# Gate projections of a decoder step by seven block products with sums on GpSimd, and a reordered final norm

## The chip, the cores and the metric

The kernel runs on one core of a Trainium2 chip. The metric is the device time in microseconds. Engines in the views are PE (TensorE; PEld its weight loads), DVE (VectorE), ACT (ScalarE), POOL (GpSimd) and SP (SyncE, which issues most DMAs).

## The reference

One step of a decoder layer in float32: 528 prompt tokens (16 meta tokens and 512) and 64 sample tokens (8 sequences of 8), 592 token columns in all. What matters here:

- `h = rms_norm(x)`, then one projection `z = h @ w_in`, whose last 2 x 1024 columns are the gates: `gate_a`, `gate_b`.
- Two attention branches: one on a latent cache (`mla`), one on the keys that an indexer picks: the best 256 of 4096 cached keys per sample token, the best 128 per prompt token.
- `x + (sigmoid(gate_a) * (mla_o @ w_br_a) + sigmoid(gate_b) * (dsa_o @ w_br_b)) @ w_o`.
- `x + ffn(rms_norm(x))`, and a final norm: `y = x * rsqrt(mean(x*x) + eps) * g` for each token.

## The kernel before

Every engine has its own order of instructions, written out by hand; semaphores (`sem`, `tick`, `upto`) join them. Tokens are five tiles of rows (four of 128 and one of 80), or 592 columns where features lie on the partitions. `hT` holds the normed input transposed: 8 blocks of 128 features x 592 columns.

**Units.** The input projection is a list `units`, walked by `pe_unit`, `act_unit` and `dve_unit`: `qi`, `sm`, `cq`, `uq`, ..., `qb`, `kb`, `vb` (five tiles each), at last the 16 gate tiles `gt`. Each gate tile is 128 gate features x 592 tokens: TensorE multiplies 8 feature blocks for 376 columns into one PSUM bank and for 216 into another (float32: two instructions per product), ScalarE takes the sigmoid from PSUM, SP stores the tile in HBM (`scratch["gates"]`). Before the tiles 2, 3, 4 and 8 `pe_own_index` puts in some indexer products. The gates' weights come in four pieces, `g0` to `g3`.

**Beside the gates** VectorE has an order of its own. It ends the picks (`pick`: MAX8, FIND_INDEX8, MATCH_REPLACE8 over 2056 scores; the last step is `picks_done`). `find_rows` (L1305 to L1348) then turns picked keys into rows of the paged cache, with operations on 64 partitions x 256 columns, all in SBUF. `dve_own_masks` follows: it takes a product out of PSUM (`fold_out`, which the latent stage's first transposes wait for) and finds two masks by rounds of MAX8 and MATCH_REPLACE8. After that `dve_latent` waits for the gates (`phase_a_done`) and clears a tile by a memset, `zeroed` (L1468).

**The latent stage** starts behind the gates. TensorE transposes cached latent rows (L803), ScalarE copies them out of PSUM, and TensorE multiplies (L1087, L1115). For the first sequence ScalarE copies out two blocks of rows, waits for `zeroed`, spreads the rotary queries into the cleared tile (`spread`, L1210) and goes on with the copies; TensorE's second dots and what follows wait for these. GpSimd starts its queue of gathers (L1985 keys and values, L987 latent rows) after `phase_a_done`; VectorE scores gathered keys (L1957, L1960), five of which can be in flight.

**The FFN** computes its up products already as seven block products with added sums: GpSimd sums weight blocks (`sum_weights`, L2582 to L2588, 512 columns each), VectorE joins products from PSUM (L2669).

**The end.** The down product runs in four quarters of 256 output features (`NY`); each is seven products (`late_product`), joined by VectorE, transposed by TensorE and added to `x2`. In the last quarter the fourth product is the last one (`add(q, 4, 21, ...)`, L2770). Ahead of it in VectorE's order stand: the product of 896 finished columns of tiles 0 to 2 with the norm weights `g_row` (L2828), and `norm_out` for tiles 3 and 4. After it come 128 columns of tiles 0 to 2: `add_last(4, ...)`, squares (ScalarE, L2485), roots, and for each tile a reciprocal, 128 columns (L2841) and 896 columns (L2843) scaled by VectorE. SP stores each tile at `y_ready`.

## Time and profile before

| | us |
|---|---|
| runs | 1588.12, 1586.64, 1584.26; median 1586.64 |
| profiled execution | 1590.6, its span 1588.8 |
| busy TensorE / VectorE / ScalarE / GpSimd | 1512.6 / 978.7 / 433.1 / 430.4 |
| mean granted TensorE clock | 0.978 |
| chain that ended last | PE 79%, issue 8%, DVE 6%, DMA 3%, ACT 2%, POOL 1% |

Times in the views are microseconds from the start of the span. An instruction that waits shows its idle time and the releaser in brackets; an instruction that is held after it started shows a longer duration. `x64` is a count of like instructions merged into one row; a float32 product is two of them.

### The profile page before, as it was taken

What the parts mean: (1) busy time and instruction counts of PE and PEld (TensorE: products, weight loads), DVE (VectorE), ACT (ScalarE), POOL (GpSimd) and SP (SyncE); (2) the same over time, 40 slices, a digit from 0 to 9 for tenths busy, and PEclk for the clock granted to TensorE, in tenths of its full rate; (3) what the DMA queues carried; (4) which work ended last, traced back from release to release, by engine and by line L of the source; (5) the groups of instructions that cost most, each with busy time, mean ns of one, the idle gap of its engine ahead of it and who ended that gap; (6) DMA issues with size and microseconds to landing.
All of it is one profiled execution on the core that took longest, in us unless ns stands there. A gap on an engine that the chain in (4) does not pass through costs nothing.

```text
span 1588.8 us, 22098 instructions
## 1 busy us (share of the span) xinstructions
PE 1512.6 (95%) x8569; PEld 979.2 (62%) x8569; DVE 978.7 (62%) x1744; ACT 433.1 (27%) x1151; POOL 430.4 (27%) x420
## 2 busy tenths in 40 slices
PE   5999999999999979999988999999999999999996
PEld 3554455344677746666564666745777777777774
DVE  3436799999999297887747745313545445484223
ACT  2131323001111345545457645011111212110002
POOL 1100000001000477667457761020333333300000
PEclk9989998999999999999999999999999999999998
DMA  6531033024330578878877872530212222142201
GB/s 172 200 120 64 12 108 126 28 81 192 121 136 39 210 227 316 282 277 329 249 235 206 306 223 75 203 110 0 78 58 77 80 80 80 50 136 73 78 0 60
DMA packets 93509, 218.40 MB, mean 137 GB/s; under 512 B 13274, under 2 KB 48878, under 8 KB 89422
## 3 DMA queue, kind: packets, MB, share of 16 engines
q0 software_dynamic: 26864, 116.66, 21.3%
q1 hardware_dynamic: 66542, 100.33, 19.3%
q8 instruction: 69, 1.13, 0.3%
q14 instruction: 34, 0.28, 0.1%
HBM read 199.99 MB, written 16.84 MB: 136 GB/s over the span
## 4 chain that ended last, share of the span: by engine, by line
PE 79%; issue 8%; DVE 6%; DMA 3%; ACT 2%; POOL 1%; SPq 0%; DVEq 0%; POOLq 0%; ACTq 0%
PE PS L2283 19%; PE PS L684 13%; PE PS L2364 10%; PE PS L2215 4%; PE PS L803 4%; PE PS L1153 4%; PE PS L1087 3%; PE PS L705 2%; PE PS L1747 2%; PE PS L735 2%; PE PS L2190 2%; PE PS L1629 2%; PE PS L1729 1%; PE PS L3021 1%; PE PS L837 1%
## 5 line engine op out<-in xcount | busy, mean ns | idle before, releaser
L2283 PE MATMUL PS<-mem 128*128 128x296 f32 x1232 | 309.5, 412 | 0.6 <-DVE mem L2669 0.6
L2283 PEld LDWEIGHTS PS<-mem 128*128 128x128 f32 x1232 | 231.7, 189 | 75.9 <-issue 1.2
L684 PE MATMUL PS<-mem 128*128 128x512 f32 (+3 forms) x580 | 235.7, 562 | 0.0
L1985 POOL DMA_INDIRECT mem<-in_cache_dsa_k,mem x128 | 138.5, 1082 | 146.0 <-issue 135.0
L684 PEld LDWEIGHTS PS<-mem 128*128 128x128 f32 (+1 forms) x580 | 101.0, 187 | 121.1 <-issue 120.9
L2364 PE MATMUL PS<-mem 128*128 128x296 f32 x616 | 155.9, 412 | 0.7 <-issue 0.7
L1985 POOL DMA_INDIRECT mem<-in_cache_dsa_v,mem x128 | 124.3, 971 | 74.2 <-PE PS L1729 36.7
L2364 PEld LDWEIGHTS PS<-mem 128*128 128x128 f32 x616 | 115.6, 189 | 38.0 <-issue 1.1
L735 PE MATMUL PS<-mem 128*128 128x216 f32 (+1 forms) x512 | 129.0, 412 | 0.0
L2669 DVE TENSOR_TENSOR mem<-mem,PS 128x296 f32<-128x296 f32 x88 | 40.6, 462 | 138.3 <-PE PS L2283 137.1
L735 PEld LDWEIGHTS PS<-mem 128*128 128x128 f32 x512 | 94.9, 189 | 33.8 <-ACT mem L531 0.7
L2582 POOL TENSOR_TENSOR mem<-mem 128x512 f32<-128x512 f32 x22 | 28.4, 1290 | 312.5 <-PE PS L2283 235.1
L803 PE MATMUL PS<-mem 128*128 128x128 f32 (+1 forms) x714 | 96.1, 291 | 13.2 <-ACT mem L813 7.0
L813 ACT COPY mem<-PS 128x512 f32<-128x512 f32 (+1 forms) x192 | 93.7, 600 | 50.0 <-PE PS L803 48.9
L1957 DVE TENSOR_TENSOR mem<-mem 128x1024 f32<-128x1024 f32 x64 | 78.5, 1226 | 44.3 <-DMA mem<-in_cache_dsa_k,mem 27.7
L803 PEld LDWEIGHTS PS<-mem 128*128 128x128 f32 (+1 forms) x714 | 83.4, 149 | 29.1 <-issue 9.9
L1960 DVE TENSOR_REDUCE mem<-mem 128x16 f32<-128x1024 f32 x64 | 78.2, 1222 | 2.2
L1291 DVE MAX8 mem<-mem 128x8 f32<-128x2056 f32 x32 | 73.7, 2304 | 0.9
L1293 DVE FIND_INDEX8 mem<-mem 128x8 uint32<-128x2056 f32 x32 | 73.4, 2294 | 0.0
L1295 DVE MATCH_REPLACE8 mem<-mem 128x2056 f32<-128x2056 f32 x32 | 73.1, 2284 | 0.0
L2215 PE MATMUL PS<-mem 128*128 128x512 f32 (+1 forms) x160 | 69.5, 592 | 0.0
L1087 PE MATMUL PS<-mem 128*64 128x512 f32 x256 | 64.0, 610 | 0.0
(357 smaller groups left out, 2041.2 us busy)
## 6 DMA issues: line engine op xcount, KB each, us to landing
mem<-in_w_in SPq DMA_DIRECT2D x10, 2048.0 KB, 8.2
mem<-in_w_ffn_g SPq DMA_DIRECT2D x11, 1024.0 KB, 5.4
mem<-in_w_ffn_u SPq DMA_DIRECT2D x11, 1024.0 KB, 5.4
mem<-in_w_ffn_d SPq DMA_DIRECT2D x8, 1408.0 KB, 9.1
tmp_gates<-mem SPq DMA_DIRECT2D x16, 296.0 KB, 2.1
mem<-tmp_gates SPq DMA_DIRECT2D x16, 296.0 KB, 4.3
mem<-in_w_o SPq DMA_DIRECT2D x2, 2048.0 KB, 10.5
mem<-in_x_prompt SPq DMA_DIRECT2D x6, 512.0 KB, 12.3
```

What stands on the lines that cost most here:

```text
L684: ins = pe.matmul(PS[0:n, b[bank], out_at:out_at + width], left[:, k, cols], w[:, k, at:at + width], start=k == 0, stop=k == k_range - 1)
L735: ins = pe.matmul(PS[:, bank, 0:c.stop - c.start], w_view(name)[:, k, at:at + 128], hT[:, k, c], start=k == 0, stop=k == KD - 1)
L803: ins = pe.transpose(bank[0:w, n, 0:k], src, ident[0:k, 0:k])
L813: act.copy(dst, src).then_inc(sem("sturn_out"), tick("sturn_out", key))
L1087: ins = pe.matmul(PS[64 * u:64 * u + 64, k % 2, :], q2[f], latT(("c", b, k, u, f)), start=f == 0, stop=False, skip_group_check=True)
L1291: link(dve.max(top, pick_scores))
L1957: dve.tensor_tensor(k, k, q_tok2.unsqueeze(1).to_broadcast([128, 2, 512]), ALU.mult).then_inc(sem("k_used"), tick("k_used", q))
L1960: dve.tensor_reduce(dots_k[:, :, 2 * q:2 * q + 2].rearrange("p h t -> p t h"), rows[:, q % 5, :].rearrange("p (t h d) -> p t h d", t=2, h= ...
L1985: gp.indirect_dma_start(rows[:, q % 5, 512 * f:512 * f + 512], None, pool_rows, bass.IndirectOffsetOnAxis(ap=kq_no[:, 2 * q + f:2 * q + f ...
L2215: ins = pe.matmul(PS[0:TW[m], 4 + 2 * (m % 2) + n, :], o_mixT[:, k, token_cols(m)], w_out[:, n, k, :], start=k == 0, stop=k == KD - 1)
L2283: ins = pe.matmul(PS[:, ffn_bank(mat, i), 0:HT], left[:, k, :], right[:, k, :], start=i in (1, 5, 6) and k == 0, stop=i in (2, 3, 4) and k ...
L2364: ins = pe.matmul(PS[:, late_bank(q, i), 0:HT], left[:, p, :], right[:, p, :], start=i in (1, 3, 6) and p == 0, stop=i in (2, 4, 5) and p ...
```

## The change

Gate tiles are taken in pairs (`NG` = 8 units `gt`). A pair is a product of a 2 x 2 block matrix of weights (4 feature blocks x 128 gates each) with a 2 x 2 block matrix of `hT` (4 feature blocks x 296 columns each), computed with seven block products instead of eight. GpSimd makes the sums of token blocks once (`gp_token_sum`, four of 1184 columns), the sums of weight blocks per pair (`gp_gate_sum`, four of 512, one pair ahead) and five joins of 296 columns per pair (`gp_gate_join`). ScalarE copies products out of PSUM for them (`keep`), and TensorE puts three of the products on top of what a bank holds. Sigmoids are taken from PSUM or from the joined sums. GpSimd's load of the first rotary rows (`gp_kpe_load(gp, 0)`) comes behind the third pair.

At the end, 768 columns (`DONE`) of every tile are squared by ScalarE and multiplied by the norm weights by GpSimd (`y_gained`) once the third quarter is added; the last 256 columns are squared and scaled per tile. VectorE's `add(q, 4, 21, ...)` comes before the scaling of tiles 3 and 4; the first 768 columns of tiles 3, 4 and 1 are scaled by ScalarE (`scaled`), of tiles 0 and 2 by VectorE. The last fourth product is split after three steps instead of five.

```diff
-        units += [("gt", i) for i in range(len(gate_tiles))]
+        NG = len(gate_tiles) // 2
+        units += [("gt", i) for i in range(NG)]
...
+        def gp_token_sum(gp, i):
+            h11, h12, h21, h22 = h_blocks
+            if i == 1:
...
+            out, one, other = {1: (g_t1, h12, h11), 2: (g_t2, h22, g_t1), 3: (g_t3, h22, h12), 4: (h12, h21, g_t2)}[i]
+            gp.tensor_tensor(out, one, other, ALU.subtract).then_inc(sem("t_summed"), tick("t_summed", i))
+        def gp_gate_sum(gp, g, i):
+            w, at = w_view(f"g{g // 2}"), 256 * (g % 2)
+            w11, w12 = w[:, 0:4, at:at + 128], w[:, 4:8, at:at + 128]
+            w21, w22 = w[:, 0:4, at + 128:at + 256], w[:, 4:8, at + 128:at + 256]
+            s2, s3, s4 = gate_sums[g % 2]
...
+            out, one, other, op = {3: (s3, w11, w21, ALU.subtract), 1: (w21, w21, w22, ALU.add),
+                                   2: (s2, w21, w11, ALU.subtract), 4: (s4, w12, s2, ALU.subtract)}[i]
+            gp.tensor_tensor(out, one, other, op).then_inc(sem("g_summed"), tick("g_summed", g, i))
+        def gp_gate_join(gp, g, key, kept_no, out, one, other):
+            gp.wait_ge(sem("gate_kept"), upto("gate_kept", g, kept_no))
+            gp.tensor_tensor(out, one, other, ALU.add).then_inc(sem("gate_joined"), tick("gate_joined", g, key))
+        def gp_gates(gp, g):
+            gp_gate_join(gp, g, 6, 6, g_six, g_six, g_one)
+            if g + 1 < NG:
+                gp_gate_sum(gp, g + 1, 3)
+                gp_gate_sum(gp, g + 1, 1)
+            gp_gate_join(gp, g, 7, 7, g_seven, g_seven, g_one)
+            gp.wait_ge(sem("gate_joined"), upto("gate_joined", g, 7))
+            gp_gate_join(gp, g, 22, 5, g_seven, g_seven, g_five)
+            if g + 1 < NG:
+                gp_gate_sum(gp, g + 1, 2)
+                gp_gate_sum(gp, g + 1, 4)
+            gp_gate_join(gp, g, 21, 4, g_four, g_four, g_one)
+            gp_gate_join(gp, g, 12, 3, g_three, g_three, g_six)
...
-                act.activation(gate_out[:, m % 2, 0:UP_A], PS[:, b[0], 0:UP_A], ACT.Sigmoid)
+        def gate_bank(g, i):
+            return PS[:, banks["gt", g][{1: 0, 2: 0, 6: 1, 7: 1, 4: 1, 5: 2, 3: 2}[i]], 0:HT]
+        def act_gates(act, g):
+            def keep(i, dst):
+                act.wait_ge(sem("product"), upto("product", "gt", g, i))
+                act.copy(dst, gate_bank(g, i)).then_inc(sem("gate_kept"), tick("gate_kept", g, i))
+            def second(slot, src, last_of_pair=False):
                 for to, at in SECOND:
-                    ins = act.activation(gate_out[:, m % 2, to], PS[:, b[1], at], ACT.Sigmoid)
-                ins.then_inc(sem("unit_act"), tick("unit_act", *u))
+                    ins = act.activation(gate_out[:, slot, to], src[:, at], ACT.Sigmoid)
+                if last_of_pair:
+                    ins.then_inc(sem("unit_act"), tick("unit_act", "gt", g))
...
+            keep(1, g_one)
+            if g:
+                act.wait_ge(sem("gate_joined"), upto("gate_joined", g - 1, 12))
+            keep(6, g_six)
+            act_own_index(act, 2 * g + 1)
+            if g:
+                act.wait_ge(sem("gate_joined"), upto("gate_joined", g - 1, 22))
+            keep(5, g_five)
...
+            keep(7, g_seven)
+            act.wait_ge(sem("product"), upto("product", "gt", g, 2))
+            if g:
+                act.wait_ge(sem("gates_stored0"), upto("gates_stored0", g - 1))
+            act.activation(gate_out[:, 0, 0:HT], gate_bank(g, 2), ACT.Sigmoid).then_inc(
+                sem("gate_kept"), tick("gate_kept", g, 2))
+            act.wait_ge(sem("gate_joined"), upto("gate_joined", g, 22))
+            if g:
+                act.wait_ge(sem("gates_stored1"), upto("gates_stored1", g - 1))
+            second(1, g_seven)
+            keep(4, g_four)
+            act.wait_ge(sem("gate_joined"), upto("gate_joined", g, 21))
+            act.activation(gate_out[:, 1, 0:HT], g_four, ACT.Sigmoid).then_inc(
+                sem("gate_kept"), tick("gate_kept", g, 21))
+            keep(3, g_three)
+            act.wait_ge(sem("gate_joined"), upto("gate_joined", g, 12))
+            second(0, g_three, True)
...
+        def pe_gates(pe, g):
+            name, at = f"g{g // 2}", 256 * (g % 2)
+            w = w_view(name)
+            pe.wait_ge(sem(f"w_{name}_in"), upto(f"w_{name}_in", name))
+            w11, w12 = w[:, 0:4, at:at + 128], w[:, 4:8, at:at + 128]
+            w21, w22 = w[:, 0:4, at + 128:at + 256], w[:, 4:8, at + 128:at + 256]
+            h11, h12, h21, h22 = h_blocks
+            s2, s3, s4 = gate_sums[g % 2]
+            for i, left, right in ((1, w11, h11), (6, s2, g_t2), (5, w21, g_t1), (7, s3, g_t3), (2, w12, h21),
+                                   (4, w22, h12), (3, s4, h22)):
+                if i in (1, 6, 5):
+                    j = {1: 0, 6: 1, 5: 2}[i]
+                    v = before["gt", g][j]
...
+                else:
+                    pe.wait_ge(sem("gate_kept"), upto("gate_kept", g, {7: 6, 2: 1, 4: 7, 3: 5}[i]))
+                if i in (6, 5, 7, 3):
+                    pe.wait_ge(sem("g_summed"), upto("g_summed", g, {6: 2, 5: 1, 7: 3, 3: 4}[i]))
+                if g == 0 and i in (6, 5, 7, 4):
+                    pe.wait_ge(sem("t_summed"), upto("t_summed", {6: 2, 5: 1, 7: 3, 4: 4}[i]))
+                for k in range(4):
+                    ins = pe.matmul(gate_bank(g, i), left[:, k, :], right[:, k, :], start=i in (1, 6, 5) and k == 0,
+                                    stop=i in (2, 4, 3) and k == 3, skip_group_check=True)
+                ins.then_inc(sem("product"), tick("product", "gt", g, i))
+                if i == 6:
+                    pe_own_index(pe, 2 * g + 1)
...
+            for g in range(NG):
+                for slot in (1, 0):
+                    j, ft = gate_tiles[2 * g + slot]
+                    if slot:
+                        sp.wait_ge(sem("gate_kept"), upto("gate_kept", g, 21))
+                    else:
+                        sp.wait_ge(sem("unit_act"), upto("unit_act", "gt", g))
+                    sp.dma_start(scratch["gates"][:, j, ft, :], gate_out[:, slot, :]).then_inc(
+                        sem(f"gates_stored{slot}"), tick(f"gates_stored{slot}", g, by=16))
+                if g in (1, 3):
+                    load_w(sp, f"g{g // 2 + 2}")
...
-            late_product(pe, q, 4, range(0, 5))
+            late_product(pe, q, 4, range(0, 3))
             pe.wait_ge(sem("y_summed"), upto("y_summed", q, 22))
             turn_last(1, (3, 4), 0, 2)
-            late_product(pe, q, 4, range(5, NPAIR))
+            late_product(pe, q, 4, range(3, NPAIR))
...
+            for m in range(NTILE):
+                act.wait_ge(sem("y_added"), upto("y_added", NY - 2, min(m // 2, 2)))
+                if m:
+                    act.wait_ge(sem("y_squared"), upto("y_squared", m - 1, 0))
+                act.activation(y_junk[0:TW[m], 0:DONE], x2[0:TW[m], m, 0:DONE], ACT.Square,
+                               accum_out=small[0:TW[m], 16 + m:17 + m]).then_inc(
                     sem("y_squared"), tick("y_squared", m, 0))
+            def rest_squared(m):
+                act.activation(rest_junk[0:TW[m], m], x2[0:TW[m], m, DONE:D], ACT.Square,
+                               accum_out=small[0:TW[m], m:m + 1]).then_inc(
+                    sem("y_squared"), tick("y_squared", m))
+            def scaled(m):
+                act.wait_ge(sem("y_inverse"), upto("y_inverse", m))
+                act.wait_ge(sem("y_gained"), upto("y_gained", m))
+                act.activation(x2[0:TW[m], m, 0:DONE], y_gained[m][0:TW[m]], ACT.Copy,
+                               scale=small[0:TW[m], 8 + m:9 + m]).then_inc(sem("y_scaled"), tick("y_scaled", m))
             for m in (3, 4):
                 act.wait_ge(sem("y_added"), upto("y_added", NY - 1, m - 1))
...
+                rest_squared(m)
+            for m in (3, 4):
                 root(act, m, "y")
-            act.wait_ge(sem("y_added"), upto("y_added", NY - 1, 4))
+            for m in (3, 4):
+                scaled(m)
             for m in range(3):
...
+                act.wait_ge(sem("y_added"), upto("y_added", NY - 1, 4 + m))
+                rest_squared(m)
             for m in range(3):
                 root(act, m, "y")
+            scaled(1)
...
-            def norm_out(m):
-                mean(dve, m, "y")
+            def rest_mean(m):
+                r = slice(0, TW[m])
+                dve.wait_ge(sem("y_squared"), upto("y_squared", m))
+                dve.tensor_scalar(small[r, m:m + 1], small[r, m:m + 1], 1.0 / D, small[r, 16 + m:17 + m], ALU.mult,
+                                  ALU.add).then_inc(sem("y_mean"), tick("y_mean", m))
+            def invert(m):
+                r = slice(0, TW[m])
                 dve.wait_ge(sem("y_root"), upto("y_root", m))
-                link(dve.reciprocal(small[0:TW[m], 8 + m:9 + m], small[0:TW[m], 8 + m:9 + m]))
-                x = x2[0:TW[m], m, :]
-                dve.scalar_tensor_tensor(out=x, in0=x, scalar=small[0:TW[m], 8 + m:9 + m], in1=g_row[0:TW[m]],
-                                         op0=ALU.mult, op1=ALU.mult).then_inc(
+                dve.reciprocal(small[r, 8 + m:9 + m], small[r, 8 + m:9 + m]).then_inc(
+                    sem("y_inverse"), tick("y_inverse", m))
+            def rest_out(m):
+                r = slice(0, TW[m])
+                dve.wait_ge(sem("y_inverse"), upto("y_inverse", m))
+                dve.scalar_tensor_tensor(out=x2[r, m, DONE:D], in0=x2[r, m, DONE:D], scalar=small[r, 8 + m:9 + m],
+                                         in1=g_row[r, DONE:D], op0=ALU.mult, op1=ALU.mult).then_inc(
                     sem("y_ready"), tick("y_ready", m))
...
+                else:
+                    for m in range(NTILE):
+                        r = slice(0, TW[m])
+                        dve.wait_ge(sem("y_squared"), upto("y_squared", m, 0))
+                        dve.tensor_scalar(small[r, 16 + m:17 + m], small[r, 16 + m:17 + m], 1.0 / D, EPS, ALU.mult,
+                                          ALU.add)
                 new = yT[:, 1, HT:NCOL]
                 add(q, 7, 7, new, first, bank(7))
                 dve.wait_ge(sem("y_summed"), upto("y_summed", q, 7))
...
-                    for m in range(3):
-                        dve.wait_ge(sem("y_squared"), upto("y_squared", m, 0))
-                        dve.tensor_scalar(small[:, 16 + m:17 + m], small[:, 16 + m:17 + m], 1.0 / D, EPS, ALU.mult, ALU.add)
-                        link(dve.tensor_tensor(x2[:, m, 0:896], x2[:, m, 0:896], g_row[:, 0:896], ALU.mult))
                     for m in (3, 4):
-                        norm_out(m)
+                        rest_mean(m)
+                    for m in (3, 4):
+                        invert(m)
                 add(q, 4, 21, yT[:, 1, 0:HT], first, bank(4))
+            dve.wait_ge(sem("g_row_in"), upto("g_row_in"))
+            for m in (3, 4):
+                rest_out(m)
             at = D - 128
-            add_last(4, x2[:, 0:3, at:D], PS[:, 1, 0:384].rearrange("p (a n) -> p a n", a=3))
+            dve.wait_ge(sem("y_turned"), upto("y_turned", NY - 1, 3))
             for m in range(3):
-                dve.wait_ge(sem("y_squared"), upto("y_squared", m))
-                dve.tensor_scalar(small[:, m:m + 1], small[:, m:m + 1], 1.0 / D, small[:, 16 + m:17 + m], ALU.mult,
-                                  ALU.add).then_inc(sem("y_mean"), tick("y_mean", m))
+                dve.tensor_tensor(x2[:, m, at:D], x2[:, m, at:D], PS[:, 1, 128 * m:128 * m + 128], ALU.add).then_inc(
+                    sem("y_added"), tick("y_added", NY - 1, 4 + m))
             for m in range(3):
-                dve.wait_ge(sem("y_root"), upto("y_root", m))
-                link(dve.reciprocal(small[:, 8 + m:9 + m], small[:, 8 + m:9 + m]))
-                dve.scalar_tensor_tensor(out=x2[:, m, at:D], in0=x2[:, m, at:D], scalar=small[:, 8 + m:9 + m],
-                                         in1=g_row[:, at:D], op0=ALU.mult, op1=ALU.mult)
-                dve.tensor_scalar(x2[:, m, 0:at], x2[:, m, 0:at], small[:, 8 + m:9 + m], None, ALU.mult).then_inc(
-                    sem("y_ready"), tick("y_ready", m))
+                rest_mean(m)
+            for m in (1, 0, 2):
+                invert(m)
+                if m != 1:
+                    dve.wait_ge(sem("y_inverse"), upto("y_inverse", m))
+                    dve.wait_ge(sem("y_gained"), upto("y_gained", m))
+                    dve.tensor_scalar(x2[:, m, 0:DONE], y_gained[m], small[:, 8 + m:9 + m], None, ALU.mult)
+                rest_out(m)
...
+                    for i in (1, 2, 3):
+                        gp_token_sum(gp, i)
...
+                        if m == 2:
+                            for i in (3, 1, 2, 4):
+                                gp_gate_sum(gp, 0, i)
...
-            gp_kpe_load(gp, 0)
+            gp_token_sum(gp, 4)
+            for g in range(NG):
+                gp_gates(gp, g)
+                if g == 2:
+                    gp_kpe_load(gp, 0)
...
+            gp.wait_ge(sem("late_product"), upto("late_product", NY - 2, 4))
+            for m in range(NTILE):
+                gp.wait_ge(sem("y_added"), upto("y_added", NY - 2, min(m // 2, 2)))
+                gp.tensor_tensor(y_gained[m][0:TW[m]], x2[0:TW[m], m, 0:DONE], g_row[0:TW[m], 0:DONE], ALU.mult).then_inc(
+                    sem("y_gained"), tick("y_gained", m))
```

## Rows read from the trace of the kernel before

**Rows 1.** The profile's page, part 1: busy time (share of the span) and instructions.

```profile
PE 1512.6 (95%) x8569; PEld 979.2 (62%) x8569; DVE 978.7 (62%) x1744; ACT 433.1 (27%) x1151; POOL 430.4 (27%) x420
```

**Rows 2.** Timeline, TensorE, gate stage: start us, duration us, engine, line, operation, count.

```profile
395.80 16.13 PE L735 MATMUL PS<-mem 128*128 128x376 f32 x64
529.31 4.87 PE L803 MATMUL PS<-mem 128*128 128x128 f32 x40
```

**Rows 3.** Timeline, VectorE, from the picks to the memset; idle time and releaser in brackets.

```profile
428.63 0.28 DVE L1309 CAST mem<-mem 64x256 f32<-64x256 uint32 x1 [1.56 <-DMA mem<-mem]
461.22 0.28 DVE L1335 TENSOR_SCALAR mem<-mem 64x256 f32<-64x256 f32 x1
469.93 0.68 DVE L1439 COPY mem<-PS 128x512 f32<-128x512 f32 x1
519.60 0.29 DVE L1460 TENSOR_TENSOR mem<-mem 128x128 f32<-128x128 f32 x1
530.68 0.48 DVE L1468 MEMSET mem<- 128x512 f32 x1 [10.79 <-ACT mem L531]
```

**Rows 4.** Timeline, all engines, start of the latent stage.

```profile
532.72 0.99 POOL L1985 DMA_INDIRECT mem<-in_cache_dsa_k,mem  x1 [99.04 <-issue]
535.21 1.01 ACT L1210 COPY mem<-mem 32x64 f32<-32x64 f32 x4
543.73 1.24 PE L1087 MATMUL PS<-mem 128*64 128x512 f32 x4
556.25 1.23 DVE L1957 TENSOR_TENSOR mem<-mem 128x1024 f32<-128x1024 f32 x1 [3.81 <-DMA mem<-in_cache_dsa_k,mem]
```

**Rows 5.** Timeline, all engines, end of the kernel.

```profile
1570.51 3.17 PE L2364 MATMUL PS<-mem 128*128 128x296 f32 x12
1578.30 0.45 DVE L2770 TENSOR_TENSOR mem<-mem,PS 128x296 f32<-128x296 f32 x1
1584.06 0.68 DVE L2843 TENSOR_SCALAR mem<-mem 128x896 f32<-128x896 f32 x1
```

**Rows 6.** One line's instructions, GpSimd: count, ns min/median/max, first and last start.

```profile
L2582 POOL TENSOR_TENSOR mem<-mem x22: 1265/1274/1656, 1038.2 to 1386.3; 128x512 f32<-128x512 f32 x22
```

**Rows 7.** The same view of three VectorE lines in the FFN stage.

```profile
L2712 DVE SCALAR_TENSOR_TENSOR mem<-mem x44: 277/279/1295, 1133.1 to 1411.8; 128x64 f32<-128x64 f32 x44
L2708 DVE TENSOR_SCALAR mem<-mem x22: 300/303/1266, 1132.1 to 1409.7; 128x64 f32<-128x64 f32 x22
L2669 DVE TENSOR_TENSOR mem<-mem,PS x88: 453/462/466, 1116.8 to 1415.7; 128x296 f32<-128x296 f32 x88
```

**Rows 8.** Timeline, VectorE and GpSimd: FFN stage, then latent stage.

```profile
1133.42 0.77 DVE L2710 SCALAR_TENSOR_TENSOR mem<-mem 128x528 f32<-128x528 f32 x1
1133.66 1.66 POOL L2582 TENSOR_TENSOR mem<-mem 128x512 f32<-128x512 f32 x1 [3.49 <-PE PS L2283]
1134.11 1.29 DVE L2712 SCALAR_TENSOR_TENSOR mem<-mem 128x64 f32<-128x64 f32 x1
...
540.73 1.23 DVE L1957 TENSOR_TENSOR mem<-mem 128x1024 f32<-128x1024 f32 x1 [9.48 <-DMA mem<-tmp_q_b]
541.50 1.27 POOL L1985 DMA_INDIRECT mem<-in_cache_dsa_k,mem  x1 [0.30 <-issue]
543.08 0.95 POOL L1985 DMA_INDIRECT mem<-in_cache_dsa_k,mem  x1 [0.30 <-issue]
```

**Rows 9.** Groups by shape, VectorE, 425.95 to 469.1 us: count | busy us, mean ns | idle.

```profile
L1325 DVE TENSOR_TENSOR mem<-mem 64x256 f32<-64x256 f32 x31 | 13.0, 419 | 1.1
L1324 DVE TENSOR_SCALAR mem<-mem 64x256 f32<-64x256 f32 x31 | 10.7, 346 | 1.1
L1342 DVE TENSOR_REDUCE mem<-mem 64x1 f32<-64x256 f32 x8 | 3.3, 412 | 0.3
```

**Rows 10.** Windows: us, busy us (count) per engine, granted TensorE clock, DMA share, GB/s.

```profile
590.10:596.30 6.20, 0.00 (x0) 0.00 (x0) 5.59 (x8) 2.39 (x8) 4.79 (x5) 0.92 1.01 392
596.30:602.30 6.00, 5.98 (x29) 5.98 (x30) 4.14 (x4) 3.49 (x6) 4.78 (x5) 0.51 0.98 407
```

116 lines of the change are left out of this document (74 added, 42 removed).

## The prediction

> **What bounds the kernel now.** I read the share of busy time first: TensorE is busy for 95% of a span of 1588.8 us [rows 1]. That is an average, so each touched stage was then read in order of time.
>
> The gate stage (timeline of TensorE) runs from 395.80 to 529.31 us, where the first transposes of the latent stage stand [rows 2]. 64 instructions (two tiles of gates) take 16.13 us; eight such pairs make 129.0 of the 133.5 us, the own-index products the other 4.5. Nothing waits: TensorE sets this stage's end.
>
> Beside it VectorE works almost as long (its timeline from the end of the picks to the memset at 530.68) [rows 3]. It ends its masks at 519.60 + 0.29 = 519.89 and then waits 10.79 us for the last gate. That memset (`zeroed`) is what ScalarE waits for before it spreads the query halves (1.01 us at 535.21), and only then can TensorE go on with its second dots, at 543.73 [rows 4]. So a second chain, VectorE's, runs some 10 us behind the bound.
>
> At the end of the kernel TensorE ends its last product at 1570.51 + 3.17 = 1573.68, but VectorE adds it only at 1578.30, because norm products for finished columns and the whole of tiles 3 and 4 stand ahead of it in its order. Its last write ends at 1584.06 + 0.68 = 1584.74 [rows 5].
>
> **The gates on TensorE.** After, a pair of tiles is seven block products of four steps, two instructions each, at a mean width of 296 columns as before: 56 instructions instead of 64, 14.1 us. Eight pairs save 16.1 us, and the stage would end at 513.2. The added waits (a product goes on top of one that ScalarE has copied out, sums must be there) have 2 to 10 us each: mostly two or three products lie between a copy and the product that waits, and a sum is made one pair ahead. ScalarE's six copies and four activations per pair are some 4 us in 14. The kpe load that moves behind the third pair on GpSimd's queue is issued at about 445 and needed at 513; the weight loads keep their places in SP's queue. I cost all of these at nothing. Were that wrong by up to 15 us, the stop that the next part finds would hide it.
>
> **What GpSimd's work costs VectorE.** Per pair GpSimd gets four sums of 512 columns and five joins of 296. It is idle there now, so its own time is free: 4 x 1.27 us [rows 6] and 5 x about 0.8 is 9.1 of 14.1 us. But the trace shows the two engines shutting each other out. A tensor_scalar that takes 0.30 us is held up to 1.27, an operation with two SBUF inputs of 0.28 us up to 1.29; an add with one input in PSUM never is (453 to 466 ns) [rows 7]. In order of time: the sum at 1133.66 comes while VectorE works on two SBUF inputs and takes 1.66 us, and VectorE's next one, at 1134.11, waits until it is over. A plain tensor_tensor takes part too: the gather that GpSimd starts at 541.50 lasts 1.27 us, until VectorE's product of 540.73 is done; the next lasts 0.95 [rows 8]. So one 512-wide sum costs VectorE 0.96 to 1.02 us; I take 0.98, its 1.27 less about 0.3 that the held operation has of its own start. A join has no row. By width it is 0.74 us, with some fixed part 0.8; less 0.3, the cost is 0.45 to 0.5, and at the most that of a whole sum, 0.98. Below nothing it can't be, as added work on the other side of a lock frees nothing. I take 0.5, nearest to the width. That is 4 x 0.98 + 5 x 0.5 = 6.4 us in each 14.1.
>
> VectorE's work from 428.63 to 461.22 [rows 3], 32.6 us, is of the held kind nearly throughout: 31 pairs of tensor_scalar and tensor_tensor, all in SBUF [rows 9]. At 14.1 - 6.4 = 7.7 us of progress in 14.1 it takes 59.7 us; about a quarter of the own-index time falls here, with nothing new for GpSimd, 0.5 less: 26.6 us more than now. From 461.22 to 470.61 half of the work is reductions (8 x 0.41) [rows 3, 9], which have one input; I cost that part at half the rate, 3.5 us more. Sum 30 us. GpSimd's work lasts until about 516, so it covers all of this. The picks before 426 and the mask rounds after 470.61 are MAX8, FIND_INDEX8 and MATCH_REPLACE8 with one SBUF input; the row nearest to them is the add with one [rows 7], so I cost them at nothing.
>
> The Trainium skill, page "SBUF — State Buffer", section "Who interferes with whom", says that a VectorE instruction contends with GpSimd when it runs in a two-port mode or, against an instruction that reads SBUF, has two SBUF inputs, and that the later one then waits for the whole of the other; one with a single SBUF input outside those modes does not. The first half agrees with the rows (1.29 for 0.28 us); for the MAX8 kind no run here shows it. By that rule the picks cost nothing and the sum stays at 30 us; without it the third rival below stands open.
>
> So `zeroed`, which with no wait would come at 519.89 + 0.03 + 0.48 = 520.4, comes at 550.4. TensorE, its gates done at 513.2, reaches its place of 543.73 at 527.6 and stands still for over 20 us. After `zeroed` come four copies (1.01), one small copy and four transposes (a tenth of 4.87 us [rows 2]): 2.0 us, so the dots of 543.73 run at 552.4, 8.7 us late. Behind the wait in ScalarE's order stand the copies of the transposed rows, then the scores that VectorE reduces, then the exponent.
>
> Two corrections. After a stop TensorE runs slower: behind 6.2 us without a matmul the granted clock was 0.51 for 6.0 us, its 1.2 GHz level [rows 10], some 2.9 us lost, here added. And VectorE now waits 3.81 us for gathered keys before 556.25 [rows 4]; GpSimd starts the gathers 14 us earlier (532.72 now, about 518.5 then), so this wait goes. Lateness behind it: 8.7 + 2.9 - 3.8 = 7.8 us. From there to 596 VectorE works without a gap and GpSimd's queue behind it, so I let nothing more be won back, and past 600 TensorE is the bound again.
>
> **The end.** Squares and norm-weight products of 768 columns move to ScalarE and GpSimd, beside the last quarter's products; GpSimd's five (estimate 1.9 us each by width, from 1545) end before 1567, and all but one of VectorE's additions there have an input in PSUM. VectorE takes up the last product as it ends, 1573.74 instead of 1578.30: 4.56 us. Two small norm products fall into the wait for the transposes; squares of 256 columns instead of 128 and three single adds cost 0.3. At the very end ScalarE scales one tile and VectorE two, so the last steps stay near 3 us. Gain 4.3 us, bounds 3.5 (the adds wait for the norm products) and 4.8 (they don't).
>
> **Sum.** 7.8 - 4.3 = +3.5 us on the profiled execution's 1590.6 us (its span and 1.8 us around it). That one stood 4.0 us over the median of 1586.64, and I carry the difference to the median: 1590. With joins at 0.45 and sums at 0.96 the delay is 27.6 us and the sum +1; with joins as dear as sums VectorE ends its held part only at about 524 and the sum is near +27.
>
> **Rivals.** (1) The lock costs less: operations on 64 partitions (all of find_rows [rows 9]) may slip between GpSimd's. Below 22 us of delay the change is faster; with none TensorE keeps its 16 us, but GpSimd's first gathers come only 14.4 us earlier: -14.4 - 4.3 gives 1568. For it: no row shows a 64-partition operation beside a sum. Against: rows 7 and 8 show every two-input kind held in full. (2) Slower: the same place, VectorE's find_rows, with joins that cost 0.7 us: 7.4 us in 14.1, a delay of some 40 us, lateness 17.8 instead of 7.8: +13.5, 1600. It decides from 31.3 us of delay on, 1.3 above my sum. For it: joins come one by one, each catching a VectorE operation of its own. Against: the width. (3) The picks are held too: 28 us of them at the same rate are 23 us more, 1613. Against it the single-input add.
>
> **Chances.** What a measurement can't tell from no change is 0.3%, 4.8 us. My sum of +3.5 with its bounds lies mostly within: 0.42 for no change. Slower, where the delay passes 31 us or the picks are held: 0.36. Faster, by rival 1 in part or whole: 0.22. The range of 1571 to 1604 leaves out the full 1568 and the dearest joins and picks; the forecast's own range is 1586 to 1595.
>
> **What would show it.** Right: VectorE's tensor_scalar of 346 ns and tensor_tensor of 419 ns have means near 0.8 us; the memset of 530.68 comes at about 550 without waiting for a gate; the last gate product ends near 513; TensorE shows one idle stretch of over 20 us ahead of its second dots, ended by ScalarE; VectorE's last add follows the last product within 0.1 us. Wrong: means still near 0.35 and 0.42 us (rival 1), MAX8 slower than now (rival 3), or gate products that wait for GpSimd in every pair, so that the stage ends after 529.

## The result: 15 to 16.5 us slower, and the profile after

The changed kernel takes 1602.85 us in the median of 4 runs (1600.21 to 1605.78), the kernel before 1586.37. The ratio is 1.0094, with a 95% interval of 1.0077 to 1.011; timed a second time it is 1.0100 (1.0083 to 1.0117), 1603.45 against 1588.25 us. The profiled execution of after was its fastest, 1600.21 us with a span of 1598.1.

TensorE has less to do, as intended. The page's line of busy time, and the timeline of TensorE from the gates to the second dots (start, duration, engine, line, operation, count; in brackets the idle time before and who ended it):

```profile
PE 1495.9 (94%) x8505; PEld 968.4 (61%) x8505; DVE 1005.5 (63%) x1744; ACT 457.4 (29%) x1206; POOL 524.6 (33%) x501
```

```profile
455.74 56.17 PE L813 MATMUL PS<-mem 128*128 128x296 f32 x224
511.75 1.91 PE L949 MATMUL PS<-mem 128*128 128x128 f32 x16
549.52 4.32 PE L949 MATMUL PS<-mem 128*128 128x128 f32 x24 [35.85 <-ACT mem L959]
553.77 1.94 PE L1238 MATMUL PS<-mem 128*64 128x512 f32 x8
563.95 1.98 PE L1238 MATMUL PS<-mem 128*64 128x512 f32 x4
```

Four pairs of tiles, 224 instructions, take 56.17 us, 14.04 a pair, and the gates end at 511.91 instead of 529.31 [rows 2]. Then TensorE transposes 16 blocks and stands still for 35.85 us. The second dots, at 543.73 before [rows 4], are at 563.95.

What it waits for is VectorE, by way of ScalarE. VectorE's timeline after, the five rows that answer to [rows 3], and its groups by shape from 395 to 560 us (count, busy us, mean ns, idle), of which the first three answer to [rows 9]:

```profile
426.97 0.29 DVE L1460 CAST mem<-mem 64x256 f32<-64x256 uint32 x1 [0.88 <-DMA mem<-mem]
484.73 0.29 DVE L1486 TENSOR_SCALAR mem<-mem 64x256 f32<-64x256 f32 x1
498.49 0.68 DVE L1590 COPY mem<-PS 128x512 f32<-128x512 f32 x1
548.17 0.29 DVE L1611 TENSOR_TENSOR mem<-mem 128x128 f32<-128x128 f32 x1
549.10 0.48 DVE L1619 MEMSET mem<- 128x512 f32 x1 [0.64 <-DVE mem L1611]
```

```profile
L1475 DVE TENSOR_SCALAR mem<-mem 64x256 f32<-64x256 f32 x31 | 21.9, 707 | 1.1
L1476 DVE TENSOR_TENSOR mem<-mem 64x256 f32<-64x256 f32 x31 | 26.5, 853 | 1.1
L1493 DVE TENSOR_REDUCE mem<-mem 64x1 f32<-64x256 f32 x8 | 3.3, 411 | 0.3
L1580 DVE MAX8 mem<-mem 128x8 f32<-128x532 f32 x17 | 12.2, 718 | 0.6
```

The stretch from the first row to the second, find_rows, had 32.59 us and has 57.76; from the second to the third it had 8.71 and has 13.76. The masks end at 548.46, 28.6 us later than before. The pairs of 346 and 419 ns have 707 and 853. The reductions, with one input in SBUF, have what they had, and so has MAX8, whose group before was this (here most of its rounds run after GpSimd's last sum; the run with the order alone, below, has them beside the sums):

```profile
L1429 DVE MAX8 mem<-mem 128x8 f32<-128x532 f32 x17 | 12.2, 718 | 0.6
```

The same in order of time, VectorE and GpSimd in one timeline:

```profile
431.51 0.91 POOL L532 TENSOR_TENSOR mem<-mem 128x296 f32<-128x296 f32 x1 [4.51 <-ACT mem L611]
431.78 0.92 DVE L1476 TENSOR_TENSOR mem<-mem 64x256 f32<-64x256 f32 x1
432.38 2.83 POOL L528 TENSOR_TENSOR mem<-mem 128x512 f32<-128x512 f32 x2
432.74 1.28 DVE L1475 TENSOR_SCALAR mem<-mem 64x256 f32<-64x256 f32 x1
434.05 1.44 DVE L1476 TENSOR_TENSOR mem<-mem 64x256 f32<-64x256 f32 x1
```

GpSimd's join of 431.51 is under way when VectorE starts its add at 431.78: that ends 0.28 us behind the join and takes 0.92 us instead of 0.42. Two sums follow (2.83 us), and VectorE's next two instructions take 1.28 and 1.44, one sum each.

The second half of the chain, ScalarE's and GpSimd's timeline at the start of the latent stage:

```profile
548.88 3.23 ACT L959 COPY mem<-PS 128x512 f32<-128x512 f32 x6 [34.96 <-DVE mem L1611]
554.44 1.00 ACT L1361 COPY mem<-mem 32x64 f32<-32x64 f32 x4
515.91 1.00 POOL L2136 DMA_INDIRECT mem<-in_cache_dsa_k,mem  x1 [2.66 <-DVE mem L1580]
```

ScalarE's first copy of that stage comes 0.42 us after the masks. GpSimd's first gather, 532.72 before, comes at 515.91. It needs the end of the gates and the row numbers, not the masks, which end 32 us later; the MAX8 line that its row names is only what VectorE had last ended by then. TensorE's clock in the standstill and behind it (windows: busy us and count of TensorE, weight loads, VectorE, ScalarE, GpSimd; granted clock; DMA share; GB/s):

```profile
513.70:549.50 35.80, 0.00 (x0) 0.00 (x0) 33.01 (x90) 0.84 (x4) 12.71 (x13) 0.57 0.61 223
562.00:568.00 6.00, 6.00 (x46) 3.07 (x48) 0.00 (x0) 1.83 (x4) 0.00 (x0) 0.65 0.00 0
```

The granted clock is 0.65 in the second window. In shorter windows it is 0.63 from 549.5 to 553.7 us, 1.00 from 553.7 to 556 and 0.50, the 1.2 GHz level, from 560 to 566.

And this is how much of the lateness is left when ScalarE takes the first exponent, the kernel before and then after:

```profile
568.18 2.01 ACT L1199 ACTIVATE mem<-mem 128x2056 f32<-128x2056 f32 x1 [5.66 <-DVE mem L1526]
```

```profile
585.58 2.01 ACT L1350 ACTIVATE mem<-mem 128x2056 f32<-128x2056 f32 x1 [1.94 <-DVE mem L1677]
```

It comes 17.4 us late. At the end of the kernel:

```profile
1583.04 4.17 PE L2517 MATMUL PS<-mem 128*128 128x296 f32 x16
1587.24 0.46 DVE L2937 TENSOR_TENSOR mem<-mem,PS 128x296 f32<-128x296 f32 x1 [0.98 <-PE PS L2517]
```

TensorE ends its last product at 1587.21 instead of 1573.68 [rows 5], 13.5 us late; VectorE takes it up 0.03 us later instead of 4.6; the span, 1598.1 for 1588.8, ends 9.3 us late, so the end's part gives back 4.2.

### The profile page after: what moved, and what is told of

It is laid out like the page before. It is cut to its first block, busy times and chain, and to the rows that moved or that the text cites. A ratio compares the mean times of both kernels' runs of the same rounds, so it can differ in the third digit from the quotient of the medians.

```text
span 1598.1 us, 22183 instructions
## 1 busy us (share of the span) xinstructions
PE 1495.9 (94%) x8505; PEld 968.4 (61%) x8505; DVE 1005.5 (63%) x1744; ACT 457.4 (29%) x1206; POOL 524.6 (33%) x501
## 4 chain that ended last, share of the span: by engine, by line
PE 74%; DVE 18%; issue 2%; POOL 2%; ACT 2%; DMA 2%; SPq 0%; DVEq 0%; ACTq 0%
PE PS L2436 19%; PE PS L838 11%; PE PS L2517 10%; PE PS L2368 4%; PE PS L949 4%; PE PS L1238 3%; PE PS L1304 3%; PE PS L859 2%; DVE mem L1446 2%; DVE mem L1444 2%; PE PS L1898 2%; DVE mem L1442 2%; PE PS L2343 2%; POOL mem L2136 2%; DVE mem L1476 2%
## 5 line engine op out<-in xcount | busy, mean ns | idle before, releaser
L2436 PE MATMUL PS<-mem 128*128 128x296 f32 x1232 | 309.5, 412 | 0.6 <-DVE mem L2836 0.6
L2436 PEld LDWEIGHTS PS<-mem 128*128 128x128 f32 x1232 | 231.8, 189 | 75.8 <-DVE mem L2836 1.0
L2517 PE MATMUL PS<-mem 128*128 128x296 f32 x616 | 155.8, 412 | 0.7 <-issue 0.7
L2517 PEld LDWEIGHTS PS<-mem 128*128 128x128 f32 x616 | 115.6, 189 | 37.9 <-issue 1.1
L813 PE MATMUL PS<-mem 128*128 128x296 f32 x448 | 113.1, 413 | 0.0
L813 PEld LDWEIGHTS PS<-mem 128*128 128x128 f32 x448 | 84.3, 189 | 27.8 <-issue 1.2
L1444 DVE FIND_INDEX8 mem<-mem 128x8 uint32<-128x2056 f32 x32 | 73.4, 2294 | 0.0
```

The lines of the kernel that those rows point to most:

```text
L813: ins = pe.matmul(gate_bank(g, i), left[:, k, :], right[:, k, :], start=i in (1, 6, 5) and k == 0, stop=i in (2, 4, 3) and k == 3, skip_gr ...
L1444: dve.max_index(picked[:, 8 * r:8 * r + 8], top, pick_scores)
L2436: ins = pe.matmul(PS[:, ffn_bank(mat, i), 0:HT], left[:, k, :], right[:, k, :], start=i in (1, 5, 6) and k == 0, stop=i in (2, 3, 4) and k ...
L2517: ins = pe.matmul(PS[:, late_bank(q, i), 0:HT], left[:, p, :], right[:, p, :], start=i in (1, 3, 6) and p == 0, stop=i in (2, 4, 5) and p ...
```

## The experiments

**GpSimd's work made narrow.** Is it GpSimd that holds VectorE?

```diff
+            if g >= 2:
+                out, one, other = out[:, 0, 0:8], one[:, 0, 0:8], other[:, 0, 0:8]
             gp.tensor_tensor(out, one, other, op)
...
-            gp.tensor_tensor(out, one, other, ALU.add)
+            gp.tensor_tensor(out[:, 0:8], one[:, 0:8], other[:, 0:8], ALU.add)
```

> The changed kernel with GpSimd's nine gate operations of a pair cut to 8 columns from the third pair's sums on (the joins in every pair), so the gates are not those of the reference; every wait and every product of TensorE stays. Theory: GpSimd's wide sums and joins hold VectorE's find_rows (the means of its 31 pairs rose from 346 and 419 ns to 707 and 853 ns), and by that VectorE's masks end 28.6 us later than before the change. Then the means fall back to about 350 and 420 ns, the masks end at about 520.5 us instead of 548.5, ScalarE starts the latent stage's copies there, TensorE stands still for 8 to 9 us instead of 35.9, and the time is 28 to 35 us below the changed kernel, 1568 to 1575 us. Rival: VectorE is slowed by what else is new beside it (ScalarE's copies, a third bank per pair, DMA traffic). Then the means stay near 700 and 850 ns and the time near 1603.

Measured: 1573.11 us (1569.63 to 1577.65), 0.9921 of before (0.9908 to 0.9935). VectorE's two groups by shape, and ScalarE's first copies in its timeline:

```profile
L1477 DVE TENSOR_SCALAR mem<-mem 64x256 f32<-64x256 f32 x31 | 10.7, 346 | 1.1
L1478 DVE TENSOR_TENSOR mem<-mem 64x256 f32<-64x256 f32 x31 | 13.2, 425 | 1.1
```

```profile
519.33 3.23 ACT L961 COPY mem<-PS 128x512 f32<-128x512 f32 x6 [5.61 <-DVE mem L1613]
```

The means are back to 346 and 425 ns, and TensorE's stop is 5.9 us (8 to 9 told). Everything else that is new beside VectorE was still there, so the rival falls: the 30 us between this run and the changed kernel are the price of GpSimd's columns.

**The joins alone made narrow** (the second half of the diff above).

> The changed kernel with GpSimd's five joins of a pair cut to 8 columns and its four sums left whole (the gates are not those of the reference). It tells the two prices apart. By the prediction's prices (0.98 us per sum, 0.5 per join) the sums alone cost 3.9 us in 14.1, find_rows takes 45 us instead of 32.6 and the masks end at about 535 us (548.5 with both): 1588 to 1592 us. If a sum costs less than a join, as a rival, the masks end before 530 and the time is below 1585; if the joins cost next to nothing because each finds VectorE between two operations, the masks end past 543 and the time is over 1597.

Measured: 1586.55 us (1583.04 to 1595.23), ratio 0.9995 (0.998 to 1.001); the masks' last instruction in the timeline, and the two groups:

```profile
533.91 0.29 DVE L1611 TENSOR_TENSOR mem<-mem 128x128 f32<-128x128 f32 x1
```

```profile
L1475 DVE TENSOR_SCALAR mem<-mem 64x256 f32<-64x256 f32 x31 | 16.5, 533 | 1.1
L1476 DVE TENSOR_TENSOR mem<-mem 64x256 f32<-64x256 f32 x31 | 19.6, 633 | 1.1
```

The masks end at 534.20, 14.3 us later than before the change and 14.3 earlier than in the changed kernel. That is the place told (about 535), and the time is 1.5 us below the range. For the price of one operation the counts are needed. From its first cast to the copy out of PSUM, find_rows takes 41.30 us before, 55.98 here with 16 sums beside it, and 71.52 in the changed kernel with 20 sums and 24 joins beside it. So a sum costs 14.7 / 16 = 0.92 us (0.98 assumed), and 30.2 - 20 x 0.92 = 11.8 us are left for the joins, 0.49 each (0.5 assumed).

**ScalarE's wait moved.**

```diff
         def act_latent(act):
             phase_a_done(act)
-            act.wait_ge(sem("own_masks"), upto("own_masks"))
...
                 if b == 0:
+                    act.wait_ge(sem("own_masks"), upto("own_masks"))
                     act.wait_ge(sem("zeroed"), upto("zeroed"))
                     spread(0)
```

> The changed kernel with one wait of ScalarE moved: it waits for VectorE's own masks (and `zeroed` behind them) only before it spreads the query halves, not ahead of its first copies of the latent stage. Theory: the 11.5 us by which the forecast missed TensorE's second dots (552.4 told, 563.95 seen) are this wait's place: behind it stood the copies of the first 40 transposes and the first dots. Then these run right behind the gates from 512 us on, VectorE's masks still end at about 548.5, the second dots stand at 552 to 553, and the time falls by 9 to 12 us to 1591 to 1594. Rival: what comes behind (VectorE's products of gathered keys, which start at 549.8 either way) is late by as much whatever TensorE does, and the time stays within 3 us of the changed kernel.

Measured: 1591.49 us (1586.36 to 1595.91), 11.4 less than the changed kernel; ratio to before 1.0028 (1.0014 to 1.0041). The masks' end and the second dots, from its timeline:

```profile
550.37 0.29 DVE L1611 TENSOR_TENSOR mem<-mem 128x128 f32<-128x128 f32 x1
554.27 1.97 PE L1238 MATMUL PS<-mem 128*64 128x512 f32 x4
```

In this execution the gates and the masks came 2.2 us later than in the first profile, and still the second dots stand at 554.27: 3.6 us behind the masks, not 15.5. The wait's place cost 11.4 us, and the rival falls: VectorE's products behind it did not keep the time where it was.

**One temporary in PSUM.** The eight tensor_scalars ahead of the reductions use it too. The bank needs two waits more, VectorE's until it is free and TensorE's until find_rows has done with it, which the diff leaves out.

```diff
+        hit_ps = PS[:, 7, 0:256]
...
-                link(dve.tensor_scalar(hit[q], page_f[q], float(p), pages_f[q, p:p + 1], ALU.is_equal, ALU.mult))
-                link(dve.tensor_tensor(phys[q], phys[q], hit[q], ALU.add))
+                link(dve.tensor_scalar(hit_ps[q], page_f[q], float(p), pages_f[q, p:p + 1], ALU.is_equal, ALU.mult))
+                link(dve.tensor_tensor(phys[q], phys[q], hit_ps[q], ALU.add))
```

> The changed kernel with one temporary of find_rows, `hit`, in a PSUM bank that nothing else uses there: VectorE's tensor_scalar then writes PSUM and its add has one input in PSUM, one in SBUF. Same work, same waits elsewhere. Theory: VectorE is held by GpSimd only where it has two inputs in SBUF or, for one input, both ends in SBUF; as with the add of 453 to 466 ns that was not held before the change. Then the 31 pairs take at most 0.40 and 0.50 us, the masks end at 520 to 525 us, and the time is 1568 to 1576 us: the change with the lock taken away. Rival 1: the tensor_scalar is still held when it writes PSUM, and half of the 28.6 us stays: about 1588. Rival 2: VectorE's accesses to PSUM are slowed beside TensorE's and ScalarE's by more than 0.2 us each, 12 us for 62: about 1583.

Measured: 1583.75 us (1581.02 to 1588.32), ratio 0.9979 (0.9967 to 0.9991). Count, ns min/median/max and first and last start of the two lines; one copy of VectorE; ScalarE's first copies:

```profile
L1479 DVE TENSOR_SCALAR PS<-mem x31: 479/480/481, 433.3 to 464.5; 64x256 f32<-64x256 f32 x31
L1480 DVE TENSOR_TENSOR mem<-mem,PS x31: 411/412/416, 433.8 to 465.0; 64x256 f32<-64x256 f32 x31
```

```profile
477.37 1.23 DVE L1505 COPY mem<-mem 64x128 f32<-64x128 f32 x1
532.26 3.23 ACT L959 COPY mem<-PS 128x512 f32<-128x512 f32 x6 [16.47 <-DVE mem L1617]
```

No instruction of either line is held, 479 to 481 and 411 to 416 ns beside the whole of GpSimd's work: the theory's reason holds, and nothing is slowed by the engines beside it, as the rivals had it. But its time is missed by 8 us, and 1583.75 is the second rival's time by half of its reason: PSUM does cost, but a fixed amount. The tensor_scalar has 480 ns with its output in PSUM instead of 346, always: 4.2 us for 31. And what stays wholly in SBUF is still held, as the copy of 477.37, 1.23 us instead of 0.22: with the reductions' 1.1 and the pairs' 4.2 that leaves some 6 of the 12 us by which the masks are late. So the masks end at about 532, not at 520 to 525.

**Both together.**

> The PSUM temporary and the moved wait of ScalarE together. With the temporary alone VectorE's masks ended at 531.9 us, 12 later than before the change: its 31 tensor_scalars have 480 ns with a PSUM end instead of 346 (4.2 us), those of the reductions 1.1, and the few operations still wholly in SBUF (copies, casts, products of scores) are still held, 5 to 6 us; ScalarE's first copies stood there until 532.26. Theory: as in the run with the wait moved alone (11.4 us less than the changed kernel), the copies and first dots then come before the masks, and the second dots at about 535: 8 to 11 us less than with the temporary alone, 1573 to 1576 us. Rival: VectorE is the bound from the masks on, and only the place of the stop changes: 1581 to 1584.

Measured: 1574.49 us (1569.07 to 1579.06), ratio 0.9914 (0.9894 to 0.9934), as told. The second dots in its timeline:

```profile
534.45 1.98 PE L1239 MATMUL PS<-mem 128*64 128x512 f32 x4
```

**The masks ahead of find_rows' last part.** On top of the run before, in VectorE's order:

```diff
-            for i in range(FINDS):
+            for i in range(NPG + 2):
                 find_rows(dve, link, i)
...
             dve.memset(flat3(qpe_z), 0.0).then_inc(sem("zeroed"), tick("zeroed"))
...
+            for i in range(NPG + 2, FINDS):
+                find_rows(dve, link, i)
```

> As the run before, and in VectorE's order the last part of find_rows (eight tensor_scalars and reductions, a few small products) stands behind the own masks and the memset of `zeroed`, not ahead. Theory: the masks end 9 to 10 us earlier, at about 520 us, when TensorE has only its first dots behind it; no stop over 3 us stays ahead of the second dots, which stand at 526 to 528 us (543.73 before the change), VectorE takes up the products of gathered keys at about 528 (540.73 before); 13 to 17 us of the gates' 16 arrive at the end, with the 4.2 of the end's part: 1566 to 1571 us. Rival: the gathers and the store and reload of the queries, not VectorE, are then last, and it gains less than 3 us over the run before: 1571 to 1575.

Measured: 1570.02 us (1563.72 to 1573.66), ratio 0.9883 (0.9861 to 0.9905): 18 us faster than the kernel before, 33 faster than the change as it was made. From its timeline, VectorE, TensorE and GpSimd:

```profile
520.69 0.29 DVE L1616 TENSOR_TENSOR mem<-mem 128x128 f32<-128x128 f32 x1
529.71 1.23 DVE L2115 TENSOR_TENSOR mem<-mem 128x1024 f32<-128x1024 f32 x1
528.58 1.08 PE L1239 MATMUL PS<-mem 128*64 128x512 f32 x4
515.77 1.00 POOL L2143 DMA_INDIRECT mem<-in_cache_dsa_k,mem  x1 [2.66 <-DVE mem L1586]
```

The masks end at 520.98, the second dots stand at 528.58, VectorE takes up the gathered keys' products at 529.71 (540.73 before, [rows 8]). This version keeps most of what the gates gained: 18.2 us less the end's 4.6 is 13.6 of their 17.4.

**The order alone, without PSUM.** As the run with the wait moved, and the masks and `zeroed` between the 16th and the 17th pair of find_rows:

```diff
-        FINDS = NPG + 3 + NT
+        FINDS, EARLY = NPG + 3 + NT, 17
...
-            for i in range(FINDS):
+            for i in range(EARLY):
                 find_rows(dve, link, i)
...
+            for i in range(EARLY, FINDS):
+                find_rows(dve, link, i)
```

> The changed kernel with the moved wait of ScalarE and, in VectorE's order, the own masks and `zeroed` ahead of the second half of find_rows (16 of its 31 pairs, the row numbers, the reductions); no PSUM, GpSimd's work as wide as in the change. Theory: MAX8 and MATCH_REPLACE8 are not held (718 and 697 ns beside GpSimd's sums as without them), so the masks can run while GpSimd works and end at about 505 to 510 us, before the gates; TensorE does not stop for them. The rest of find_rows runs last, half of it held, to about 530, where VectorE takes up the products of gathered keys (540.73 before the change, 549.80 in it): 1569 to 1576 us. Rival: the gathers of keys, which need the row numbers and now come at about 523 instead of 516, are last and give back 5 us or more: 1577 to 1583.

Measured: 1583.72 us (1580.63 to 1588.42), ratio 0.9974 (0.996 to 0.9988): the rival, to 0.7 us. VectorE, GpSimd and TensorE in the timeline, and the masks' MAX8 by shape:

```profile
511.62 0.29 DVE L1611 TENSOR_TENSOR mem<-mem 128x128 f32<-128x128 f32 x1
529.73 1.16 POOL L2138 DMA_INDIRECT mem<-in_cache_dsa_k,mem  x1 [16.54 <-DVE mem L1488]
546.32 5.04 PE L949 MATMUL PS<-mem 128*128 128x128 f32 x32 [2.90 <-DMA mem<-in_cache_mla_ckv,mem]
566.72 0.38 PE L1288 MATMUL PS<-mem 128*64 128x2 f32 x4 [8.37 <-ACT mem L1349]
```

```profile
L1580 DVE MAX8 mem<-mem 128x8 f32<-128x532 f32 x17 | 12.2, 718 | 0.6
```

The masks end at 511.91, near what the theory has, and TensorE runs on; their MAX8 has 718 ns with GpSimd's sums beside it, too. But the row numbers, the other thing that VectorE owes, now come late: GpSimd stands for 16.54 us until they are found and gathers from 529.73 on (515.77 in the run before). VectorE then stands for 8.12 us until 552.63 for gathered keys, ScalarE's first exponent comes at 564.56 (550.38 in the run before), and TensorE waits 8.37 us for it; 2.90 us more go to latent rows that stand behind the keys in GpSimd's queue. The exponent's 14.2 us are about the 13.7 between the two runs' medians.

**The end's part alone**, on the kernel before.

> The kernel before with the end's part of the change alone (early squares and norm-weight products, tiles finished singly), gates as before. Theory: the end gains by itself what the trace of the changed kernel shows of it, 4.2 us (the lateness falls from 13.5 us at the last quarter's products to 9.3 at the last instruction): 1582 us. Rival: GpSimd's five norm-weight products delay VectorE's additions of the last quarter when these come at their old times, and less than 2 us is left: 1584 to 1587.

Measured: 1583.26 us (1581.05 to 1587.01), ratio 0.9975 (0.9962 to 0.9988): 4.6 us, as told.

**Further profiles of both kernels.** The two profiled executions stood 9.3 us apart, the medians 15 to 16.5.

> The changed kernel once more, timed beside the kernel before on the same chip, for a second profile of it. The one profiled execution of each kernel stood 9.3 us apart, the medians 16.5; if the profiled executions were the odd ones, the medians here stand 13 to 17 us apart again, and the second profile shows the same stop of about 36 us with the lateness regained at another place than at 915 us.

> The kernel before once more, for a second profile of it. Between the profile of before and that of the run with the end's part alone, instructions up to the last quarter are the same, yet the second was 4.75 us ahead from 804 to 904 us and 0.14 ahead from 914 on. If that is from execution to execution, this profile differs from the first by several us at the same two places, around 561 to 615 us and at the first products of the branch weights (904 to 914 us), and nowhere else by over 1.5.

> The changed kernel a third time, for a third profile. Its two profiles regained 2.1 and 0.9 us at the first products of the branch weights against the profile of before, and both were the fastest executions of their kernel. If the place varies by itself, this one stands elsewhere there, by up to 4 us.

The medians stood 15.2 us apart in the second timing, so the 9.3 us between the two first profiles were the odd pair: the execution of before stood 4.2 us above its kernel's median and that of after 2.6 below. The second profile of before lay within 2.0 us of the first throughout, instruction by instruction on VectorE, and took 1590.91 us; the several us expected at two places did not come. The second of after, 1601.47 us, has the same stop of TensorE, 35.86 us, and ends 1.2 us behind the first; it regains lateness at the same place, not at another as expected. The third of after took 1607.8, and its distance is nearly twice the 4 us expected: to 815 us never over 2.3 us behind the first, then 4.2 at 820 and 7.6 from 930 on, but for a stretch of up to 10.0 around 1035. Windows of the third and then the first at the earlier place, and in the same order TensorE's products at the later:

```profile
815.00:830.00 15.00, 12.54 (x165) 8.91 (x163) 3.78 (x12) 6.44 (x15) 3.62 (x4) 0.77 0.69 235
```

```profile
811.00:826.00 15.00, 11.72 (x180) 8.14 (x178) 3.69 (x12) 7.22 (x16) 4.00 (x5) 1.00 0.82 260
```

```profile
921.03 0.62 PE L1880 MATMUL PS<-mem 128*8 128x128 f32 x16 [1.74 <-DMA mem<-in_cache_dsa_v,mem]
925.62 2.80 PE L1898 MATMUL PS<-mem 128*128 128x376 f32 x8 [1.81 <-DMA mem<-in_w_br_a]
```

```profile
915.34 0.63 PE L1880 MATMUL PS<-mem 128*8 128x128 f32 x16 [0.86 <-DMA mem<-in_cache_dsa_v,mem]
918.05 2.79 PE L1898 MATMUL PS<-mem 128*128 128x376 f32 x8
```

At the earlier place the granted clock is 0.77 in one and 1.00 in the other; at the later TensorE waits 1.74 us for gathered values and 1.81 for the branch weights, where the first profile shows 0.86 and no wait. So two executions of the same kernel part by 7.6 us, most of it behind the touched stages at the gates. What makes the difference stays open.

## Where the prediction failed, and where it was right

The forecast was 1590 us, no change that can be measured, within 1586 to 1595. The kernel is slower by 15 to 16.5 us, and the interval of the ratio lies clear of 1. That 1602.85 still lies in the wide range of 1571 to 1604, 1.15 us below its end, is luck: the range reached so far for dearer joins, which did not come. By its steps:

- **The gates**, told to end at 513.2: 511.91. The stage also starts 1.7 us earlier (394.13), as in the second profile of before (394.14), so that is the execution's. The waits that were costed at nothing cost next to nothing; no product of the stage waits for an engine.
- **GpSimd's price to VectorE**, told as 26.6 us for find_rows and 3.5 for the part with reductions, 30 in all: 25.2 and 5.05, 30.2 in all, two misses that cancel. The masks end only 28.6 us late because find_rows began 1.66 earlier, as it did in the second profile of before. A sum and a join were priced rightly (0.92 and 0.49 us), as the run with narrow joins shows. One row was read too simply: the gather of 541.50 ends 0.8 us after VectorE's product, not with it; no price hangs on that. The MAX8 kind is free, as told: the picks' FIND_INDEX8 has 2295 ns beside GpSimd's first sums and 2294 before, so the third rival did not happen. Nor did the first, as operations on 64 partitions are held as fully as others (up to 1.47 us for 0.42). The Trainium skill's rule (page "SBUF — State Buffer", section "Who interferes with whom") that VectorE instructions with one SBUF input outside the two-port modes don't contend agrees with MAX8's 718 ns, with and without GpSimd's work beside it.
- **`zeroed`**, told to end at 550.4: 549.58.
- **The second dots, told at 552.4: 563.95. This is the step that failed**, its term of 8.7 us being 20.2. The prediction let TensorE run on to those dots and hung 2.0 us of work behind VectorE's chain: four copies, one small one, four transposes. The trace shows TensorE stopped at 513.7, and 15.5 us between the masks' end and those dots: six copies, 24 transposes, four copies, the first dots, the small dots, 18 transposes. ScalarE waits for the masks (`own_masks`) ahead of everything it does in the latent stage, at the head of its function; the prediction read only the wait further down, for `zeroed`. In the trace of before that wait shows nowhere, because the masks, 519.89, were 10 us early for ScalarE's first copy; `zeroed` was seen because it stood in a timeline beside its waiter. Moving that one wait gave 11.4 us back, and 20.2 less 11.4 is 8.8, near the 8.7 that was told.
- **The clock behind a stop**, told as 2.9 us behind the second dots: the low clock is there, but most of its cost comes ahead of them. An estimate from the same instructions before and after (24 transposes in 4.32 us for 3.11, small dots and 18 transposes in 8.41 for 7.85) puts 1.8 us ahead, within the 20.2, and 0.9 behind (6.17 for 5.27 from the second dots on).
- **What VectorE's wait for gathers gives back**, told as 3.8: that wait is gone, and the lateness falls from 20.2 at the second dots to 17.4 at the first exponent, as 20.2 + 0.9 - 3.8 has it.
- **Past 600 us nothing**: from there on the first profile wins back 3.1 us by the last product, the second 2.9 and the third loses 2.3 (the last two against the second profile of before). Executions of one kernel part by more than that, so this step is neither shown nor refuted.
- **The end**, told as 4.3: 4.2 in the profile, 4.6 alone.

The second rival's 1600 is near the time by a mechanism that did not happen: joins cost 0.49 us, not 0.7. With 20.2 for 8.7 and 0.9 for 2.9 in it the sum is 20.2 + 0.9 - 3.8 - 4.3 = 13.0. The medians show 15.2 and 16.5; the 2 to 3 us more are traced to no step and stay open.

## What to carry over

Before work is taken from one engine, list the first waits of every engine at the place where the gain is to arrive, from the program's order: a wait that was always met early had no row in the trace here, and it was the one that turned into the stop. Work given to GpSimd was paid for by VectorE in the operations beside it that have two SBUF inputs, or go from SBUF to SBUF as a tensor_scalar, copy or cast; one operand in PSUM ended that here, at a fixed 0.13 us per tensor_scalar and nothing per add, and work that isn't held (MAX8 rounds, reductions) can be ordered beside GpSimd's. Where an engine owes two things to two others, moving one ahead only helps until the other becomes late: the run with the order alone had its masks at 511.91 us and still took 1583.72, where the run that kept the row numbers early took 1570.02.

## What the hardware showed

A tensor_scalar of 64 x 256 from SBUF took 346 ns to SBUF and 480 ns to PSUM, and the second was the same to 1 ns beside GpSimd's work and without it. The Trainium skill, page "VectorE: DVE Perf Modes", section "Why PSUM operands drop a tier", says that a PSUM operand shuts out the mode that uses both SBUF ports; both numbers agree with it, the longer time and the freedom from GpSimd. Not expected was the price in sum: 31 such instructions gave back 4.2 of the 25 us by which the pairs had been held. And GpSimd hardly paid: its sums in the changed kernel (count, ns min/median/max) have a median of 1291 ns, those of the FFN stage 1274 [rows 6], while the mean of VectorE's adds doubled.

```profile
L528 POOL TENSOR_TENSOR mem<-mem x32: 1271/1291/1494, 375.1 to 495.6; 128x512 f32<-128x512 f32 x32
```
